# A transformer layer on eight cores: the sums of VectorE, and the order of the first pass and of the turn after FFN 1

### What does this kernel compute?

```python
h = x
f = _swiglu(_rmsnorm(h, ffn1_pre_g[i]), ffn1_w_gate[i], ffn1_w_up[i], ffn1_w_down[i])
h = h + 0.5 * _rmsnorm(f, ffn1_post_g[i])
u = _rmsnorm(h, mix_pre_g[i])
proj = u @ w_in[i]                      # q, keys, values, gates
...                                     # sparse attention and gated linear attention
h = h + _rmsnorm(mix, mix_post_g[i])
f = _swiglu(_rmsnorm(h, ffn2_pre_g[i]), ffn2_w_gate[i], ffn2_w_up[i], ffn2_w_down[i])
h = h + 0.5 * _rmsnorm(f, ffn2_post_g[i])
h = h + _rmsnorm(p[i] @ ple_proj[i] * sigmoid(h @ ple_gate[i]), ple_post_g[i])

def _swiglu(u, wg, wu, wd):
    return (jax.nn.silu(u @ wg) * (u @ wu)) @ wd
```

### Which lines change?

GpSimd's sums of squares, weight sums, differences of activations and residual additions all go to VectorE (`dve_add`, `dve_sums`, `dve_d`, `dve_residual`). The first pass loads x chunk by chunk for both halves and multiplies the two halves of a chunk one after the other; T1, T2 and T4 are rounded later. At the turn the norms come in the order 2, 3, 4, 5 with the squares of norm 2 in three parts, u_lo follows one chunk behind the residual, and two tiles of the second half are taken together. Down of turns 1 to 9 takes two rows ahead and not four.

```diff
--- before.py
+++ after.py
...
-X_LOADS = [(1, 0, 1), (1, 1, 2), (1, 2, 4), (1, 4, 6), (1, 6, 8), (0, 0, 2), (0, 2, 4), (0, 4, 6), (0, 6, 8)]
+X_LOADS = [(0, HALF, SEQ), (0, 0, HALF)] + [(c, 0, SEQ) for c in range(1, KC)]
...
-    def pool_sums(pool, t, m):
-
-
-        first, second = [raw(6 * t + m + 2 * c).rearrange("p (j a n) -> p j a n", j=PAIRED, a=2) for c in range(2)]
-        a11, a12, a21, a22 = [x[:, :, a, :] for x in (first, second) for a in range(2)]
+    def dve_sums(dve, t, m, first):
+
+
+        units = [raw(6 * t + m + 2 * c).rearrange("p (j a n) -> p j a n", j=PAIRED, a=2) for c in range(2)]
+        a11, a12, a21, a22 = [x[:, :, a, :] for x in units for a in range(2)]
         s1, s2, s3 = [chunked(s_raw[:, i, :]) for i in range(3)]
         made = 8 * (t - 1) + 4 * m
-        at0 = PRODUCTS * m
+        if not first:
+            dve.wait_ge(sums_made, made + 2)
+            dve.wait_ge(lo_ready, rounds_of(op_at(t, PRODUCTS * m + S2)))
+            dve.tensor_tensor(s2, a12, s2, ALU.subtract).then_inc(sums_made, 1)
+            return
         for c in range(2):
             u = 6 * t + m + 2 * c
-            pool.wait_ge(raw_loaded[raw_slot(u)], 16 * loads_to(u))
+            dve.wait_ge(raw_loaded[raw_slot(u)], 16 * loads_to(u))
 
         def freed(i):
             if m == UP:
-                pool.wait_ge(lo_ready, rounds_of(op_at(t, i)))
+                dve.wait_ge(lo_ready, rounds_of(op_at(t, i)))
             elif t > 1:
-                pool.wait_ge(lo_ready, rounds_of(op_at(t - 1, PRODUCTS + i)))
+                dve.wait_ge(lo_ready, rounds_of(op_at(t - 1, PRODUCTS + i)))
             else:
-                pool.wait_ge(sq_pooled, adds(2))
+                dve.wait_ge(*added(0, KC - 1))
 
         freed(S1)
-        pool.tensor_tensor(s1, a21, a22, ALU.add).then_inc(sums_made, 1)
+        dve.tensor_tensor(s1, a21, a22, ALU.add).then_inc(sums_made, 1)
         freed(S4)
-        pool.wait_ge(sums_made, made + 1)
-        pool.tensor_tensor(s2, s1, a11, ALU.subtract).then_inc(sums_made, 1)
-        pool.tensor_tensor(s3, a11, a21, ALU.subtract).then_inc(sums_made, 1)
-        pool.wait_ge(sums_made, made + 2)
-        pool.wait_ge(lo_ready, rounds_of(op_at(t, at0 + S2)))
-        pool.tensor_tensor(s2, a12, s2, ALU.subtract).then_inc(sums_made, 1)
-
-
-
-    NORM_ORDER = [1, 0, 2, 4, 3, 5]
+        dve.wait_ge(sums_made, made + 1)
+        dve.tensor_tensor(s2, s1, a11, ALU.subtract).then_inc(sums_made, 1)
+        freed(S3)
+        dve.tensor_tensor(s3, a11, a21, ALU.subtract).then_inc(sums_made, 1)
+
+
+
+    NORM_ORDER = [1, 0, 2, 3, 4, 5]
     NTH = {k: n for n, k in enumerate(NORM_ORDER)}
 
-    SHARED = [2, 4, 5]
-    SPLIT = [2]
+
+    PARTS = {k: [range(0, 3), range(3, 6), range(6, 8)] if k == 2 else [range(KC)] for k in NORM_ORDER}
...
+    def dve_add(dve, k, c):
+
+        part = next(p for p in PARTS[k] if c in p)
+        dve.wait_ge(*squared(k, c))
+        if c > part[1]:
+            dve.wait_ge(*added(k, c - 1))
+        dve.tensor_tensor(squares(k, part[0]), squares(k, part[0]), squares(k, c), ALU.add).then_inc(sq_summed, 1)
...
-    def pool_residual(pool, h):
-
-        pool.wait_ge(x_back[h], 16)
-        for c in range(KC):
-            pool.wait_ge(f_scaled, 8 * h + c + 1)
-            pool.tensor_tensor(half(xT, c, h), half(xT, c, h), half(fT, c, h), ALU.add).then_inc(x_ready, 1)
+        if c == 0:
+            dve.wait_ge(rb_ready, NTH[k] + 1)
+            dve.wait_ge(x_back[h], 16)
+        at0 = VEC_AT["ffn1_post_g"] + c
+        dve.scalar_tensor_tensor(half(fT, c, h), half(fT, c, h), vec[:, at0:at0 + 1], PS[:, norm_bank(k), :], ALU.mult, ALU.mult)\
+           .then_inc(f_scaled, 1)
+        dve.wait_ge(f_scaled, 8 * h + c + 1)
+        dve.tensor_tensor(half(xT, c, h), half(xT, c, h), half(fT, c, h), ALU.add).then_inc(x_ready, 1)
...
     def dve_pass(dve, t):
         dve_op(dve, t, 5)
         dve_op(dve, t, 6)
+        dve_sums(dve, t, UP, True)
         dve_u(dve, t, GATE, 2)
         dve_op(dve, t, 7)
         dve_c11(dve, t, GATE)
         dve_op(dve, t, 8)
         dve_u(dve, t, GATE, 3)
         dve_op(dve, t, 9)
+        dve_sums(dve, t, UP, False)
...
         if t < LAST:
             for r in range(16):
                 dve_keep(dve, t, r)
-                if r in (3, 4, 7, 8):
-                    dve_op(dve, t + 1, {3: 1, 4: 2, 7: 3, 8: 4}[r])
+                if r == 1:
+                    dve_sums(dve, t + 1, GATE, True)
+                if r in (4, 5, 7, 8):
+                    dve_op(dve, t + 1, {4: 1, 5: 2, 7: 3, 8: 4}[r])
+                if r == 5:
+                    dve_sums(dve, t + 1, GATE, False)
...
-            pool_norm(pool, 1)
-            pool_norm(pool, 0)
-            for j in range(PAIRED):
-                pool_d(pool, j)
-            for t in range(1, ITERS):
-                for m in (GATE, UP):
-                    pool_sums(pool, t, m)
-            for k in NORM_ORDER[2:]:
-                if k in (4, 5):
-                    pool_residual(pool, k % 2)
-                pool_norm(pool, k)
...
+            dve_first(dve, 0, 0)
+            for c in range(1, KC):
+                for h in (1, 0):
+                    dve_first(dve, h, c)
+                if c in (1, 3):
+                    for i in range(c + 1, c + 3):
+                        dve_piece(dve, i)
+                if c > 1:
+                    for k in (1, 0):
+                        dve_add(dve, k, c - 1)
+            for n in range(4, 6):
                 dve_op(dve, 0, n)
+            for k in (1, 0):
+                dve_add(dve, k, KC - 1)
+            for n in range(6, 8):
+                dve_op(dve, 0, n)
             for j in range(PAIRED):
...
+            T_LATE = [(i, j) for i in (T1, T2, T4) for j in range(PAIRED)]
             for r in range(16):
                 if r % 2 == 0:
-                    dve_keep(dve, 0, r)
-                if r in (1, 3):
-                    for j in (r - 1, r):
-                        dve_t(dve, T4, j)
-                if r in (4, 6, 8, 10):
-                    dve_op(dve, 1, {4: 1, 6: 2, 8: 3, 10: 4}[r])
+                    if r > 0:
+                        dve_keep(dve, 0, r)
+                    if r in (2, 4):
+                        dve_op(dve, 0, 9 + r // 2)
+                    for i, j in T_LATE[r - 2:r] if r > 0 else ():
+                        dve_t(dve, i, j)
+                if r == 4:
+                    dve_sums(dve, 1, GATE, True)
+                if r in (6, 8, 10, 12, 14):
+                    dve_op(dve, 1, r // 2 - 3)
+                if r == 8:
+                    dve_sums(dve, 1, GATE, False)
...
+            for c in (5, 7):
+                dve_add(dve, 2, c)
+            for r, n in ((8, "gk0"), (9, "gk1")):
+                dve_keep(dve, LAST, r)
+                dve_rest(dve, UNIT_OF[n])
             dve_norm(dve, 2)
             dve.wait_ge(vec_kept, 1)
             for r in (10, 11):
                 dve_keep(dve, LAST, r)
 
+            for c in range(KC):
+                dve_residual(dve, 2, c)
+                if c > 0:
+                    dve_input(dve, 0, c - 1)
+                if c in (1, 2, 3, 4):
+                    dve_keep(dve, LAST, 11 + c)
...
+            for k in range(KC):
+                for h in (1, 0):
+                    pe_first(pe_, 0, h, k)
+            for k in range(KC):
+                pe_first(pe_, 1, 1, k)
+                if k in (3, 4):
+                    pe_sum_up(pe_, 4 - k)
+                if k in (5, 6):
+                    pe_row(pe_, 6 - k)
+            pe_.wait_ge(rb_kept, 2)
+            for k in range(KC):
+                pe_first(pe_, 1, 0, k)
 
             pe_down(pe_, 0, 0, 16, 0)
+            EARLY = 2
...
-                    pe_down(pe_, t, 0, 16, 4)
+                    pe_down(pe_, t, 0, 16, EARLY)
...
-            first_tiles(SIDE_BY_SIDE)
+            tiles_together(range(SIDE_BY_SIDE))
             for v in range(SIDE_BY_SIDE, len(V_TILES)):
                 name, i = V_TILES[v]
+                if v == len(BOTH):
+                    tiles_together(range(v, v + LATER_TOGETHER))
```

More of the change, by code:

```diff
@@ L602, in build @@
-    SPLIT = [2]
+        dve.wait_ge(sums_made, made + 1)
[3 more added lines that the diff above has]
+    NORM_ORDER = [1, 0, 2, 3, 4, 5]
+    NTH = {k: n for n, k in enumerate(NORM_ORDER)}
+    PARTS = {k: [range(0, 3), range(3, 6), range(6, 8)] if k == 2 else [range(KC)] for k in NORM_ORDER}
+    ADDED = [(k, c) for c in range(1, KC) for k in (1, 0)] + \
+            [(k, c) for k in NORM_ORDER[2:] for part in PARTS[k] for c in part[1:]]
@@ L604, in norm_bank, with squared, added @@
+    def squared(k, c):
+        if k < 2:
+            return sq_ready, 2 * c + 2 - k
+        return sq_ready, KC * 3 + 2 * c + k - 2 if k in (3, 4) else KC * NTH[k] + c + 1
+    def added(k, c):
+        return sq_summed, ADDED.index((k, c)) + 1
     def norm_bank(k):
         return 7 - k % 2
-    def adds(k):
```

(234 more changed lines are left out.)

45 lines of the change are left out of this document (16 added, 29 removed).

### What did one profiled run look like?

The page is one execution under the profiler, slowest core; times in us unless marked ns, Lnnn a source line. Parts: engine busy times, 40 slices in busy tenths (PEclk is TensorE's granted clock), DMA queues, the critical chain, the costliest instruction groups (busy, mean ns, idle before and its releaser), DMA issues. The chain is left out here.

```text
span 1107.9 us, 12991 instructions; the slowest of 8 cores (1098.5 to 1107.9 us)
## 1 busy us (share of the span) xinstructions
PE 1049.3 (95%) x4900; PEld 851.9 (77%) x4900; DVE 718.4 (65%) x977; ACT 427.6 (39%) x684; POOL 189.5 (17%) x148
## 2 busy tenths in 40 slices
PE   6799999999999999999999999978999999999986
PEld 5678788787878787887878788666888776877865
DVE  6894665747585756657474856758623534689885
ACT  7463323131322223231313224433322444578775
POOL 5512110212121121102121210475000000000000
PEclk8899999999999999999999999989999899999998
DMA  8011212011211112121111114301352221689991
GB/s 244 24 58 45 70 39 60 37 57 58 57 58 39 57 45 70 39 61 37 57 57 57 58 38 151 115 1 63 117 188 95 58 97 60 215 265 337 321 350 51
DMA packets 33469, 108.12 MB, mean 98 GB/s; under 512 B 3688, under 2 KB 4480, under 8 KB 33152
## 3 DMA queue, kind: packets, MB, share of 16 engines
q1 hardware_dynamic: 33264, 107.25, 30.0%
q10 hardware_dynamic: 144, 0.05, 0.0%
HBM read 106.76 MB, written 0.52 MB: 97 GB/s over the span
## 5 line engine op out<-in xcount | busy, mean ns | idle before, releaser
L866 PE MATMUL PS<-x_op,r_hi 128*128 128x512 f32 x1120 | 344.7, 389 | 0.0
L866 PEld LDWEIGHTS PS<-x_op,r_hi 128*128 128x128 f32 x1120 | 210.3, 188 | 43.6
L866 PE MATMUL PS<-x_op,r_lo 128*128 128x512 f32 x560 | 217.8, 389 | 0.0
L888 PE MATMUL PS<-h_hi,r_hi 128*128 128x512 f32 x352 | 139.8, 397 | 7.1 <-DVE fT L994 3.9
L888 PE MATMUL PS<-h_lo,r_hi 128*128 128x512 f32 x352 | 137.2, 390 | 0.0
L888 PE MATMUL PS<-h_hi,r_lo 128*128 128x512 f32 x352 | 137.1, 389 | 0.0
L994 DVE TENSOR_TENSOR fT<-fT,PS 128x512 f32<-128x512 f32 x160 | 105.9, 683 | 39.4 <-PE PS L888 38.7
L866 PEld LDWEIGHTS PS<-x_op,r_lo 128*128 128x128 f32 x560 | 105.1, 188 | 21.9
L539 ACT ACTIVATE r_hi<-w_raw 128x512 fp32r<-128x512 f32 x108 | 66.8, 622 | 101.6 <-PE PS L888 87.5
L544 DVE TENSOR_TENSOR r_lo<-w_raw,r_hi 128x512 fp32r<-128x512 f32 x108 | 94.1, 875 | 2.1 <-ACT r_hi L539 2.1
L888 PEld LDWEIGHTS PS<-h_hi,r_hi 128*128 128x128 f32 x352 | 66.0, 188 | 29.3 <-DVE fT L994 9.0
(11 more groups left out here) (343 smaller groups left out, 1819.0 us busy)
## 6 DMA issues: line engine op xcount, KB each, us to landing
w_raw<-in_weights SPq DMA_DIRECT2D x116, 512.0 KB, 3.7
w_more<-in_weights SPq DMA_DIRECT2D x56, 512.0 KB, 12.6
xT<-in_xt SPq DMA_DIRECT2D x2, 2048.0 KB, 14.6
w<-in_cmp_w SPq DMA_DIRECT2D x16, 256.0 KB, 3.8
x_first<-in_xt SPq DMA_DIRECT2D x7, 512.0 KB, 12.6
early_gains<-in_early_gains SPq DMA_DIRECT2D x1, 1536.0 KB, 7.7
late_gains<-in_late_gains SPq DMA_DIRECT2D x1, 1024.0 KB, 10.5
w_raw<-in_weights SPq DMA_DIRECT2D x4, 128.0 KB, 4.8
```

What stands on the lines that cost most here:

```text
L866: mm = pe_.matmul(PS[:, bank, :], a, b, start=(OPENS[i] and j == 0 and s == 0), stop=(j == PAIRED - 1 and s == 2), skip_group_check=True)
L888: mm = pe_.matmul(PS[:, ring[r % 4], :], a, b, start=(c == 0 and s == 0), stop=(c == 1 and s == 2))
```

### What were the times without the change?

| what | value |
|---|---|
| time, median of 3 | 1112.86 us (1110.82 to 1114.88) |
| the profiled execution | 1109.58 us, its span 1107.9 us (core 3) |
| PE, DVE, ACT, POOL busy | 95%, 65%, 39%, 17% |
| PE busy in 0 to 30, 30 to 60, 60 to 90 us | 20.34, 24.06, 28.99 us |
| DVE busy in the same | 19.57, 25.39, 25.82 us |
| PE busy in 200 to 300 us and in the three hundreds after it | 99.40, 99.41, 98.72, 99.29 us |
| PE busy in 700 to 740, 740 to 780 us | 33.01, 34.77 us |
| granted clock 20 to 30, 40 to 50, 730 to 740 us | 0.70, 0.66, 0.53 |
| PE busy in those three | 9.92, 5.02, 7.41 us |
| PE's waits from 90 to 680 us | 2.5 us for fT (9 times), 2.0 us for h_lo (3 times) |
| GpSimd adding squares (L643), mean of one | 1520 to 1637 ns |
| GpSimd adding the residual (L710), u_lo on DVE (L724), mean of one | 1435 ns, 1402 ns |

### What did the forecast say?

The prediction took TensorE to bound the ten middle turns of FFN 1. Opening -8, turn to the projections -8, clock -3 and first down product +2 summed to -17 us, 1096 us, range 1087 to 1107 us.

### Did it help?

Run time went down by 2.7%.

The kernel after takes 1081.72 us (median of 10 runs, lowest 1079.12) against 1112.96 us: a ratio of 0.9728, 95% interval 0.9691 to 0.9765, or 31 us less, where 17 us were forecast and 1087 us was the lower end of the range. One run in ten of each kernel took over 1200 us with the clock of a die reduced; the ratio leaves such runs out.

What follows compares the result with a forecast made beforehand.

Steps and rivals of the forecast that it cites:

- The middle: Ten turns of FFN 1: VectorE's added sums cost it 5.5 us per turn, its additions get faster, TensorE doesn't notice: 0 us.
- The opening: Start of the kernel: chunks with both halves together and sums of squares on VectorE recover about 8 of 13 us of waits.
- The turn: Turn from FFN 1 to the projections: faster residual additions and earlier u_lo recover about 8 of 13 us of TensorE's waits.
- the clock: Clock drops around the waits of opening and turn cost about 3, 2 and 3.5 us; 3 us counted back.
- VectorE's room in the middle: Turns of 60 us in FFN 1: the three sums for UP fit into a VectorE idle time of 3.9 us.
- The first down product: First down of FFN 1: it meets VectorE full with late halves of T1, T2, T4 and loses about 2 us more.
- The other side: Ten turns: VectorE's in-order queue delays h_lo or kept rows 2 us each, opening gains little; about 1118 us; slower: 0.07.

### Why was the prediction wrong?

The direction was right and the size was not: 17 us were forecast and 31 us came, 1081.72 us against a range of 1087 to 1107 us. The main cause of the measured outcome is that GpSimd's additions had slowed those of VectorE. Beside GpSimd a VectorE addition with both operands in SBUF took 1.77 or 1.78 us, alone 0.69 us, and GpSimd had run where TensorE waited for VectorE.

This is shown for the middle, turns 1 to 10 of FFN 1. With the weight sums alone put back on GpSimd it grew from 576.6 to 596.1 us (591.8 us on the core whose clock stayed full). With the same sums on GpSimd, begun only after the turn's h_lo (the low parts of the hidden activations, which down multiplies) was made, it was 576.6 us again. With the additions of the opening alone put back, the opening grew from 58.6 to 66.5 us, 7.9 of its 14.1 us. The opening's additions were moved but not held back, so there the slowing isn't parted from the length of GpSimd's own additions. So 17 of the 31 us are traced to who adds; the rest of the opening and the turn to the projections are not.

The kernel before showed the waits of the middle, of its down products (L888), on core 3 from 96 to 683 us (us in total, times, longest):

```profile
PE PS L888 <- DVE fT L994: 2.5, 9, 0.3
PE PS L888 <- DVE h_lo L923: 2.0, 3, 1.0
```

Of the 14 us missed, 9.4 are the middle, 4.2 the opening and the turn (23.2 us measured against 19 with the clock), and 2.3 the first down product; the end of the kernel took 2.4 us back.

- **The middle: 0 us forecast, 9.4 us measured. This step failed.** The prediction saw that additions of 1.77 us would fall to 0.69 us and concluded that TensorE, busy over 98% of the time, would not notice. But those additions stand ahead of h_lo and of the rows of fT that VectorE keeps, and every down product waited for both. The prediction gave nothing for the two waits above. The true gaps, by the starts of the matmuls, were 1.0 to 1.2 us per down on average, in nine downs. They look shorter in the waits, since a matmul is shown with 389 ns and so reaches 0.16 us past the start that the next could have had. The sign was in the counts: 867 matmuls in 200 us, where one every 0.2267 us makes 882 and the kernel after has 884.
- **The opening: 8 us of waits forecast, and 3 us of clock for it and the turn together; 14.1 us measured. Mis-sized.** The prediction said that VectorE and ScalarE would have as much work per chunk as TensorE, so that not all of the waits would come back. That counted too little for VectorE's recovery. On core 3 from 5 to 55 us its rounding took 17 us less (for x 743 ns in place of 1516 ns each) against some 12 us of additions and differences taken over, so its list became shorter in time, not longer. TensorE's waits there fell by 10.6 us, from 13.1 to 2.5 us (without 2.5 us at the start of either kernel), and the clock stayed at 1.00 on seven of the eight cores. The chunk order, which the prediction put first, is worth 0.7 us when VectorE adds: with x taken half by half again the opening took 59.3 us.
- **The turn: 8 us forecast; 7.7 us in the projections and 1.4 us in the last down product measured.** The size is right, in part by luck, since the reason given fits only in part. The prediction counted 13 us of waits, which is all of them (13.6 us); the two that it names are 10.9 us. It expected the residual addition and u_lo to come near 0.7 us, and they did, 692 ns and, from 1402 ns, 744 ns. But with the residual back on GpSimd the stretch took the same 189.1 us, and the wait for u_lo fell only from 5.2 to 4.1 us. The wait for a last sum of squares fell from 5.7 to 0.5 us and is most of the gain. The clock, of which the prediction wanted some back here, still fell to 0.84 and 0.83 on core 3.
- **VectorE's room in the middle: right.** The eight sums per turn fit its idle times; TensorE had no wait from 80 to 660 us on core 3.
- **The first down product: 2 us more forecast, 0.3 us less measured.** VectorE was full there as forecast (9.96 of 10 us busy from 60 to 70 us on core 0), but TensorE waited 0.8 us in all.
- **The other side, 2 us lost per turn because VectorE's queue is served in order**, did not come about. A loss of that size came only with the weight sums on GpSimd and two rows ahead: gaps of 1.3 to 1.7 us per turn before h_lo.

### What carries over to other kernels?

When two engines get in each other's way, a moved piece of work is worth not only its own length but what it no longer slows: compare the mean of one instruction beside the other engine and alone, and look for the places where a slowed one stands ahead of something that the bottleneck waits for. It need not be moved to another engine: here a wait that started GpSimd's weight sums 6.7 us later gave the whole gain of the middle. On an engine with pipelined instructions count instructions per stretch and don't trust a busy share of 99%: 867 in place of 884 matmuls in 200 us was 9 us of this kernel. The busy time of the weight loads showed it too, 162.1 us in place of 165.6.

### What did the runs show of the hardware?

- Two VectorE additions in a row took 1.77 and 1.78 us in place of 0.69 while GpSimd worked beside them in the kernel before, and GpSimd's took 1.55 and 1.75 us in place of 1.30. With the weight sums alone put back it was 1.78 us twice, and 1.64 and 1.75 us. In such a train VectorE's start 1.70 us apart and GpSimd's 1.5 to 1.75 us, which looks as if the two engines took turns; that isn't shown beyond these times.
- VectorE's additions that read one operand from PSUM were not slowed. In the kernel before, over eight cores, 308 of them overlapped a GpSimd addition by more than 0.3 us and took 0.67 to 0.69 us; 391 with both operands in SBUF took 0.68 to 1.82 us, median 1.63.
- In the opening the loss of clock went with TensorE's waits. On core 3 the granted clock was 0.96, 0.70 and 0.66 in three stretches of 10 us before (10 to 20, 20 to 30 and 40 to 50 us), and 1.00 in all of them after. The low values are a mean of two levels: from 43.5 to 49.5 us the clock was 0.50, which is 1.2 GHz of 2.4.
- Four kernels that ran on one chip had granted clocks of 0.956 to 0.979 by core, and needed 201 to 203 us for the attention and what follows; two nearly equal ones on another had 0.984 to 0.994 and needed 197 us. Such a difference of 5 us is half of what the middle gave, so the parts of this change were read from stretches and not from times.
